# A gate block beside the mLSTM gate rows, column groups for the row split, joint denominators, and squares added on GpSimd

## The edit

- The first gate block (four tiles) is made in `mlstm`, beside the gate rows, into PSUM banks 6 and 7; ScalarE copies it to SBUF beside the turning block, and applies SiLU in `merge1`. `merge1` makes seven gate blocks, and the plan of the ring has the eighth modulation block directly behind the seventh; both are folded at the end.
- The row split writes its four results to four column groups of one bank.
- In the units the arguments of the two context tiles are made by ScalarE, inside the exponential (column as bias); the other two stay on VectorE. The denominators of both token tiles are treated together, the numerators of a unit wait for all outputs of the unit before, and arguments wait for the exponentials.
- In `merge_out` GpSimd adds the eight squares into one tile, and one product with ones sums it over the partitions.

```diff
--- before.py
+++ after.py
@@ -308,7 +308,9 @@
                 self.ends[f"hgrn{half}"] = R.plan(mixed([b for o in (O_HFF, O_HFB, O_HI, O_HQ)
                                                          for b in col_blocks(w1, o + c, 512)]))
             self.ends["mlstm"] = R.plan(mixed(col_blocks(w1, O_MQ, 2048)))
-            self.ends["gates1"] = R.plan(mixed(col_blocks(w1, O_GA, 1024) + col_blocks(w1, O_GB, 3072)))
+            gate_blocks = col_blocks(w1, O_GA, 1024) + col_blocks(w1, O_GB, 3072)
+            self.ends["gates1"] = R.plan(gate_blocks[:1] + mixed(gate_blocks[1:]) + mods[:1])
+            del mods[:1]
             self.ends["merge1"] = R.plan(col_blocks(d["w_branch_a"], 0, D) + col_blocks(d["w_branch_b"], 0, D)
                                          + col_blocks(d["w_out"], 0, D))
             self.ends["experts1"] = R.plan([whole_block(d["w_gate"][0]), whole_block(d["w_up"][0]), whole_block(d["w_gate"][1])])
@@ -1127,7 +1129,8 @@
             @block.tensor
             def _(pe):
                 for g in range(4):
-                    ins = pe.matmul(ps[0:4, g, :], self.ident[0:16, 4 * g:4 * g + 4], mif[0:16, :], start=True, stop=True)
+                    ins = pe.matmul(ps[32 * g:32 * g + 4, 0, :], self.ident[0:16, 4 * g:4 * g + 4], mif[0:16, :], start=True, stop=True,
+                                    skip_group_check=True)
                 ins.then_inc(row_made, 1)
 
             @block.vector
@@ -1135,9 +1138,9 @@
                 dve.wait_ge(row_made, 1)
                 for which, g in ((0, 0), (1, 2)):
                     dst = self.ml_rows[which]
-                    dve.tensor_copy(dst[0:4, 0, :], ps[0:4, g, :])
+                    dve.tensor_copy(dst[0:4, 0, :], ps[32 * g:32 * g + 4, 0, :])
                     for a in (0, CTX):
-                        dve.tensor_copy(dst[0:4, 1, a:a + SEQ], ps[0:4, g + 1, a:a + SEQ][:, ::-1])
+                        dve.tensor_copy(dst[0:4, 1, a:a + SEQ], ps[32 * g + 32:32 * g + 36, 0, a:a + SEQ][:, ::-1])
 
 
     def mlstm(self):
@@ -1154,6 +1157,8 @@
         natem = A.take(2, SEQ)
         mask = A.take(2, 2, SEQ)
         small = A.take(4)
+        self.early_gates = Arena(self.arena_t, self.ml_rows_end - 6 * 2 * TOK - 4 * SEQ, self.ml_rows_end - 6 * 2 * TOK).take(4, SEQ)
+        assert A.at >= self.ml_rows_end >= self.ml_area + 4 * 4 * SEQ + 4 * SEQ + 6 * 2 * TOK
         S = lambda name: self.sem("ml_" + name)
         sv, sa = S("vector_rows"), S("scalar_rows")
         rowsin, turned, mset = S("rows4_loaded"), S("turned"), S("masks_set")
@@ -1163,6 +1168,16 @@
             def _(sp):
                 sp.dma_start(rows4[0:4], d["k_rows4"].rearrange("p (a b) -> p a b", b=P)).then_inc(rowsin, 16)
                 sp.wait_ge(rowsin, 16)
+
+            @block.tensor
+            def _(pe):
+
+                w, used = self.ring.take(pe)
+                for t in range(4):
+                    for k in range(KT):
+                        pe.matmul(ps[:, 6 + t // 2, t % 2 * SEQ:(t % 2 + 1) * SEQ], w[:, k, t * P:(t + 1) * P], self.hT[:, k, CTX:TOK],
+                                  start=k == 0, stop=k == KT - 1)
+                pe.drain().then_inc(used, 1)
 
             @block.gpsimd
             def _(pool):
@@ -1225,6 +1240,11 @@
                         ins = pe.transpose(ps[:, 0, 4 * i:4 * i + 4], natem[0:4, dr, c * P:(c + 1) * P], self.ident[0:4, 0:4])
                 ins.then_inc(turned, 1)
 
+            @block.scalar
+            def _(act):
+                for i in range(2):
+                    act.activation(self.early_gates[:, 2 * i:2 * i + 2, :], ps[:, 6 + i, :].rearrange("p (k t) -> p k t", k=2), ACT.Copy)
+
             @block.vector
             def _(dve):
                 dve.wait_ge(turned, 1)
@@ -1242,7 +1262,7 @@
                 def arguments(u):
                     h, dr = units[u]
                     if u >= 2:
-                        pe.wait_ge(argd, u - 1)
+                        pe.wait_ge(exped, u - 1)
                     pe.matmul(ps[:, u % 2, 0:SEQ], rows4[0:4, h, :], natmu[0:4, dr, :], start=True, stop=True).then_inc(bmade, 1)
                     if dr == 0:
                         if h >= 2:
@@ -1258,7 +1278,7 @@
                     pe.wait_ge(pmask, u + 1)
                     for c in range(2):
                         if u >= 1:
-                            pe.wait_ge(nkept, 2 * u - 1 + c)
+                            pe.wait_ge(nkept, 2 * u)
                         use = tiles[dr, c]
                         for i in use:
                             ins = pe.matmul(ps[:, 6 + c, 0:ML_DV + 1], Pm[u % 2][:, i, c * P:(c + 1) * P], V[:, i, h, :],
@@ -1272,9 +1292,14 @@
 
             @block.scalar
             def _(act):
+
                 for u in range(8):
+                    h, dr = units[u]
                     act.wait_ge(argd, u + 1)
-                    act.activation(arg[u % 2], arg[u % 2], ACT.Exp).then_inc(exped, 1)
+                    for c in range(2):
+                        i = (dr * NC + c) * 4 + h
+                        act.activation(arg[u % 2][:, c, :], ps[:, u % 2, 0:SEQ], ACT.Exp, bias=cols[:, i:i + 1])
+                    act.activation(arg[u % 2][:, 2:4, :], arg[u % 2][:, 2:4, :], ACT.Exp).then_inc(exped, 1)
 
             @block.gpsimd
             def _(pool):
@@ -1286,29 +1311,29 @@
             def _(dve):
                 def outputs(u):
                     h, dr = units[u]
+                    dve.wait_ge(nmade, 2 * u + 2)
+                    em = cols[:, 32 + dr * 8:40 + dr * 8].rearrange("p (c h) -> p c h", h=4)[:, :, h:h + 1]
+                    den, s, n = ps[:, 6:8, ML_DV:ML_DV + 1], small[:, 0:2].unsqueeze(2), 3 * u
+                    dve.scalar_tensor_tensor(s, den, -1.0, em, ALU.mult, ALU.max).then_inc(vd, 1)
+                    dve.wait_ge(vd, n + 1)
+                    dve.tensor_tensor(s, s, den, ALU.max).then_inc(vd, 1)
+                    dve.wait_ge(vd, n + 2)
+                    dve.reciprocal(s, s).then_inc(vd, 1)
+                    dve.wait_ge(vd, n + 3)
                     for c in range(2):
-                        dve.wait_ge(nmade, 2 * u + c + 1)
-                        num, n = ps[:, 6 + c, :], 3 * (2 * u + c)
-                        em = cols[:, 32 + (dr * 2 + c) * 4 + h:33 + (dr * 2 + c) * 4 + h]
-                        den, s = num[:, ML_DV:ML_DV + 1], small[:, c:c + 1]
-                        dve.scalar_tensor_tensor(s, den, -1.0, em, ALU.mult, ALU.max).then_inc(vd, 1)
-                        dve.wait_ge(vd, n + 1)
-                        dve.tensor_tensor(s, s, den, ALU.max).then_inc(vd, 1)
-                        dve.wait_ge(vd, n + 2)
-                        dve.reciprocal(s, s).then_inc(vd, 1)
-                        dve.wait_ge(vd, n + 3)
+                        num = ps[:, 6 + c, 0:ML_DV]
                         r = self.r_all[:, c, h * ML_DV:(h + 1) * ML_DV]
                         if dr == 0:
-                            ins = dve.tensor_scalar(r, num[:, 0:ML_DV], small[:, c:c + 1], None, ALU.mult)
+                            ins = dve.tensor_scalar(r, num, small[:, c:c + 1], None, ALU.mult)
                         else:
-                            ins = dve.scalar_tensor_tensor(r, num[:, 0:ML_DV], small[:, c:c + 1], r, ALU.mult, ALU.add)
+                            ins = dve.scalar_tensor_tensor(r, num, small[:, c:c + 1], r, ALU.mult, ALU.add)
                         ins.then_inc(nkept, 1)
                 for u in range(8):
                     h, dr = units[u]
                     dve.wait_ge(bmade, u + 1)
                     if u >= 2:
                         dve.wait_ge(pmade, u - 1)
-                    for c in range(NC):
+                    for c in range(2, NC):
                         i = (dr * NC + c) * 4 + h
                         ins = dve.tensor_scalar(arg[u % 2][:, c, :], ps[:, u % 2, 0:SEQ], cols[:, i:i + 1], 0.0, ALU.add, ALU.min)
                     ins.then_inc(argd, 1)
@@ -1342,7 +1367,9 @@
 
             @block.tensor
             def _(pe):
-                self.products(pe, [self.feature_tiles(hT, CTX, TOK)] * 8, made, freed, mods=8)
+                self.products(pe, [self.feature_tiles(hT, CTX, TOK)] * 7, made, freed, mods=7)
+                self.mod_at.append(self.ring.pass_by())
+                self.mod_fold(pe)
                 self.mod_fold(pe)
 
             @block.scalar
@@ -1354,9 +1381,11 @@
                 for i in range(2):
                     act.wait_ge(meaned, i + 1)
                     act.activation(ss[i], ss[i], ACT.Sqrt).then_inc(rooted, 1)
-                for t in range(32):
+                for k in range(4):
+                    act.activation(gates[0][:, k, :], self.early_gates[:, k, :], ACT.Silu, bias=self.P_("b_ga")[:, k:k + 1])
+                for t in range(28):
                     act.wait_ge(made, t + 1)
-                    g, k = divmod(t, 8)
+                    g, k = divmod(t + 4, 8)
```

(20 more changed lines are left out.)

## The computation

```python
# mLSTM, 4 heads, two directions, stabilized form, for head h and direction dr:
#   F = cumsum(log_sigmoid(f));  I = i - F;  M = running max of I
#   weights[s, t] = exp(I[s] - M[t]) * (k[s] . q[t])      for s not after t
#   num = sum_s weights * v[s];  den = sum_s weights
#   r[t] += num / max(|den|, exp(-(F + M)[t]))
# merge of the two branches, o (HGRN) and r (mLSTM):
#   ya = norm(o) * silu(h @ w_ga + b_ga);  yb = norm(r) * sigmoid(h @ w_gb + b_gb)
#   y  = (ya @ w_branch_a) * sigmoid(h @ w_g1 + b_g1) + (yb @ w_branch_b) * sigmoid(h @ w_g2 + b_g2)
#   x  = x + g1 * (y @ w_out);  rstd = 1 / sqrt(mean(x * x) + eps)
# modulation: silu(c) @ w_ada + b_ada and silu(c_2) @ w_mod_2 + b_mod_2, 6 vectors of width 1024 each
```

## Baseline

| | |
|---|---|
| time, median of 3 runs | 2357.06 us (2353.69 to 2359.96) |
| the profiled execution | 2359.91 us, span 2358.1 us |
| mean granted clock of TensorE (1 is 2.4 GHz) | 0.931 |
| busy: TensorE products / VectorE / ScalarE / GpSimd | 88% / 34% / 16% / 6% |
| row split (L1130 to L1140) | 559.9 to 569.6 us |
| gate rows (first block of mlstm) | 570.3 to 586.5 us |
| eight units (third block) | 588.7 to 640.9 us |
| gates and modulations (first block of merge1) | 641.7 to 762.7 us |
| merge1b: the sum of squares (L1450) | 16 passes: 8 between products, 0.43 us more per pair; 8 at the end, 862.30 to 864.30 us |

### Its profile

The page is one execution under the profiler, slowest core; times in us unless marked ns, Lnnn a source line. Parts: engine busy times, 40 slices in busy tenths (PEclk is TensorE's granted clock), DMA queues, the critical chain, the costliest instruction groups (busy, mean ns, idle before and its releaser), DMA issues. The chain is left out here.

```text
span 2358.1 us, 26561 instructions
## 1 busy us (share of the span) xinstructions
PE 2075.6 (88%) x10892; PEld 1341.8 (57%) x10892; DVE 806.8 (34%) x1694; ACT 365.8 (16%) x607; POOL 143.7 (6%) x214
## 2 busy tenths in 40 slices
PE   6998998985899988999899899779999789887876
PEld 3477457642688865555555485546888644333332
DVE  4267157466654232111111124676111321111111
ACT  2122023001211021111111211102110201000001
POOL 1004003200100000000000010014000100000000
PEclk8999999997999998999999899889999979989898
DMA  8340250132067458999999932200433689999996
GB/s 323 107 179 1 85 206 8 48 141 108 1 252 275 172 216 344 429 430 431 430 431 429 392 135 78 72 1 12 143 125 125 258 337 429 430 429 429 430 428 272
DMA packets 112075, 564.15 MB, mean 239 GB/s; under 512 B 11037, under 2 KB 17889, under 8 KB 86885
## 3 DMA queue, kind: packets, MB, share of 16 engines
q1 hardware_dynamic: 111566, 562.56, 59.1%
q10 hardware_dynamic: 407, 0.13, 0.0%
HBM read 561.62 MB, written 1.05 MB: 239 GB/s over the span
## 5 line engine op out<-in xcount | busy, mean ns | idle before, releaser
L661 PE MATMUL ps<-arena 128*128 128x256 f32 (+1 forms) x2304 | 638.3, 438 | 25.6 <-PEq L336 14.0
L661 PEld LDWEIGHTS ps<-arena 128*128 128x128 f32 x2304 | 440.1, 192 | 214.9 <-issue 164.6
L2759 PE MATMUL ps<-arena 128*32 128x512 f32 x1024 | 139.3, 665 | 39.6 <-DMA arena<-in_w_e_up 35.5
L2022 PE MATMUL ps<-arena 128*128 128x256 f32 (+1 forms) x448 | 130.0, 451 | 4.1 <-DMA arena<-in_w_in 2.4
L1803 PE MATMUL ps<-arena 128*32 128x512 f32 x1024 | 123.6, 599 | 9.2 <-issue 9.1
L1847 PE MATMUL ps<-arena 128*128 128x256 f32 x512 | 125.7, 401 | 0.7 <-ACT arena L1899 0.7
L601 DVE SCALAR_TENSOR_TENSOR arena<-arena 128x512 f32<-128x512 f32 x168 | 123.8, 751 | 4.6
L2022 PEld LDWEIGHTS ps<-arena 128*128 128x128 f32 x448 | 86.6, 195 | 46.6 <-issue 33.9
L1847 PEld LDWEIGHTS ps<-arena 128*128 128x128 f32 x512 | 99.7, 200 | 15.7 <-ACT arena L1899 1.6
L2759 PEld LDWEIGHTS ps<-arena 128*32 128x32 f32 x1024 | 29.5, 116 | 126.9 <-issue 88.1
L1838 PE MATMUL ps<-arena 128*32 128x512 f32 x512 | 70.7, 624 | 20.7 <-DMA arena<-in_w_down 13.5
(11 more groups left out here) (452 smaller groups left out, 2431.3 us busy)
## 6 DMA issues: line engine op xcount, KB each, us to landing
arena<-in_w_gate SPq DMA_DIRECT2D x34, 2048.0 KB, 30.2
arena<-in_w_in SPq DMA_DIRECT2D x33, 2048.0 KB, 7.8
arena<-in_w_up SPq DMA_DIRECT2D x33, 2048.0 KB, 30.9
arena<-in_w_down SPq DMA_DIRECT2D x32, 2048.0 KB, 28.1
arena<-in_w_e_gate SPq DMA_DIRECT2D x32, 2048.0 KB, 29.1
arena<-in_w_e_up SPq DMA_DIRECT2D x32, 2048.0 KB, 25.2
arena<-in_w_e_down SPq DMA_DIRECT2D x32, 2048.0 KB, 33.0
arena<-in_w_ada SPq DMA_DIRECT2D x12, 2048.0 KB, 8.5
```

What stands on the lines that cost most here:

```text
L661: ins = pe.matmul(self.ps[:, n % NBANK, 0:cols], lhsT(w, k), rhs(w, k), start=k == 0, stop=k == kt - 1)
L2022: ins = pe.matmul(ps[:, n % NBANK, 0:TOK if kind == "b" else SEQ], w[:, k, t % 4 * P:(t % 4 + 1) * P], cols[kind](k), start=k == 0, stop=k ...
L2759: ins = pe.matmul(ps[q * CAP:(q + 1) * CAP, n, :], xe[e // pair % 2][:, 4 * h + q, e % pair * CAP:(e % pair + 1) * CAP], mat(b)[:, q, n * ...
```

## Forecast, written ahead of the run

It took TensorE to fill the gate stage and VectorE to set the units' period of about 5.9 us. Its terms, 9.5 + 5 + 5.5 + 2.6 - 0.5 = 22 us less, gave 2335 us, 2327 to 2345 with 8 chances in 10.

## Timing with the edit

Run time went down by 0.77%.

The changed kernel took 2340.01 us (median of 4 runs, 2337.09 to 2342.33), the kernel before 2356.47 us in the runs beside it: a ratio of 0.9923, 95% interval 0.9906 to 0.9941, or 16.5 us less. The forecast was 22 us less, 2335 us. The profiled execution of the changed kernel has a span of 2339.6 us.

The account below looks back on a forecast made before the run.

Parts of the forecast that it names:

- The moved gate block: In merge1's gates, one 14.06 us block moves beside the row chain: 9 to 10 us gained, 0.5 us lost there.
- The row split in column groups: In the row split, eight passes taking 6.98 us one after the other go to four column groups: 5 us off.
- The units: In the mLSTM units, 4.5 us from shorter periods plus 2 from a warm TensorE less 1 at the end: 5.5 us.
- the first of the three terms: In the units, VectorE's period of about 5.9 us gets 0.6 us shorter a unit, 4.5 us in all.
- The squares: At the merges' ends, one product after a GpSimd addition replaces eight square products: 1.3 us each, 2.6 in all.
- All earlier by the same amount after the merges: Behind the changed stages, barriers stand between stages, so the expert loads start earlier by as much as was gained.
- The way to a slower kernel that the prediction named: In row chain and units, half clock stays: moved block 27 us, units 7.5 us each, kernel 2366 us; slower 0.02.

## Looking back

### Why the prediction was right in sign and range, and too large by a third

The prediction was 22 us less in five terms; measured were 16.5 us less (ratio 0.9923, 0.9906 to 0.9941). The main cause of the gain is the gate block that moved out of a stage which TensorE fills into one where it stood idle. With that part alone undone the kernel took 2354.28 us, 0.9978 of the kernel before (0.9963 to 0.9994); with it 2340.01, 0.9923. By the lengths of the stages the block is worth 6.1 us in merge1 and 3.3 us in mlstm.

1. The moved gate block, forecast to give 9.5 us in merge1, less 0.5 us in the gate rows. The mechanism held: a block is 14.06 us (15.07 with its fold), and the gate rows kept their 16.4 us, so the half microsecond was not lost. The term was mis-sized: merge1's first block became 6.1 us shorter (121.3 to 115.2), which is 15.07 less 1.69 at its start and 7.3 at its end. The prediction saw the two last modulation blocks requested together and a wait of about 5 us more behind the last product (7.3 us were measured), and missed two things. The second sum writes over the row that an earlier fold reads, and that fold stood behind the last gate block: 2.66 us of VectorE's time, gone when the fold was put ahead (the block was then only 0.9 us shorter, as the first of the two loads was ready 1.5 us later). And half clock falls into the first products of the stage: its first two gate blocks took 29.92 us where they took 28.23 before, the first at a granted clock of 0.89. In two of the other kernels with seven gate blocks that did not happen, and merge1's first block was 113.5 us long.

2. The row split in column groups, forecast 5 us. From the first pass to the last copy it took 9.6, 8.2 and 9.6 us in three traces before and 4.0 to 4.9 us after; with one column group put back in the changed kernel 8.2. That is 3.3 to 5.6 us by the clock in the stretch, about as forecast. At the same granted clock of 0.50 the eight passes take 6.98 us in one group and 1.89 us in four. One reading in the prediction was off without harm: the 1024 passes that it took as a model were busy for 123.6 us at 599 ns each, which is a fifth of their own durations and not a quarter. The stage that holds it, mlstm_in, took 135.0 us on average before, 130.4 to 130.8 in five kernels with the column groups (128.5 in the changed kernel's own trace), so I count 4.5 us. The Trainium skill, TensorEngine Tiling (Array Packing), section Performance Considerations, gives fourfold column tiling for a left side of 32 columns (here it has 4). The traces agree, with 1.89 us against 6.98.

3. The units, forecast 5.5 us: 4.5 from a shorter period, 2 from a warm TensorE, less 1 at the end. mlstm became 4.4 us shorter (71.3 to 71.5 before, 67.0 after, the same to 0.1 us in every trace of the changed units). The mechanism held, and the first of the three terms was mis-sized. The period fell from about 5.9 to 5.25 us in the later units (VectorE's products start at 595.92, 606.42 and 616.92 us, two units apart), but the first two periods did not fall: from the first of the eight products to the last it is 40.5 us before and 37.7 after, 2.8 us less and not 4.5. The start gave 1.8 us in the units and 0.5 us in the turning block, and the end cost 0.8 us. With the old units alone put back, mlstm took 69.7 us; with the gate block alone put back 70.3 us, as TensorE then ran the first 20 us of the units at 0.69 of its clock, not 0.91 (0.80 in the kernel before). Counted from the kernel before, the moved block alone is thus worth 1.7 us in mlstm and the new units alone 1.1 us, but together 4.4 us: each makes the other worth more.

4. The squares, forecast 2.6 us for the two merges. This step failed. By the change of the squares each merge is 1.2 us shorter, nearly the 1.3 forecast. But the GpSimd additions leave TensorE with 0.70 us of work in the merge's last 6 us, where it had 2.50, and router1 then begins at half clock. With GpSimd's additions as the only change, router1 took 22.0 us against 20.6 in three traces of the kernel before, route2 19.6 against 16.5 to 18.2, and the kernel 1.0013 of the time before (0.9994 to 1.0031): nothing won. With four unused products in that gap of the changed kernel and all else unchanged, router1 was back at 20.56 us, where six kernels without them had 22.0 to 23.5 us; so TensorE's idle time and not GpSimd's work is the cause there, by one trace. route2 took 19.4 to 19.7 us in all seven traces with the additions on GpSimd and 16.5 or 18.2 us in the four without, and the granted clock of its first 15 us was 0.61 or less, against 0.75 or more. What lowers it there is open: the filling did not help. The Trainium skill, TensorE: Matmul & The Clock Gate, section What's actually happening, says that the full clock has to be released by activity, and that the moment of the switch differs from run to run. The traces agree with both: the clock stayed full with the four products and not without them, and behind the same 0.70 us of products and 3.52 us of waiting router1 took 23.0 us in one kernel and 22.0 in another. Whether the clock falls differs too: with the merge ending alike (2.50 and 2.49 us of products in its last 6) router1 took 20.6 us in three traces of the kernel before and 22.2 us in the changed kernel with the squares back on TensorE.

5. All earlier by the same amount after the merges: held for the expert loads, as far as can be seen. moe1, which streams weights, took 463.0, 467.9 and 467.7 us in the kernel before and 463.2 to 468.7 us in the kernels with the change; its length in one pair of traces (463.0 and 468.5) looked like 5.5 us given back, and is variation. The three stages behind it took back most of it: with them the sum is 881.1, 881.7 and 881.5 us before and 882.4 us after. What makes moe1 vary was not tried.

The terms as measured, 6.1, 4.5, 4.4 and about 0, sum to 15 us. Another 0.7 us, not forecast, came from a granted clock of 0.89 and not 0.82 in the first weight block of the first merge; what is left is within the variation of stages that the change does not touch (setup and gla, 429.0 to 434.3 us).

The way to a slower kernel that the prediction named, half clock through rows and units, did not occur: the granted clock beside the gate rows was 0.90.

### What to carry to other kernels

Work moved into another engine's idle stretch is paid back at its own length minus what now ends last in the stage it left; look there for a buffer whose reader stands behind the last large block. Before taking small products off TensorE at the end of a stage, read the granted clock of the next stage's first products: 2.4 us saved in the two merges were worth nothing, as router1 took 1.4 us more and route2 at least as much (1.4 to 3.1 us). Two changes that meet in one stage can be worth more than the sum of both alone (4.4 us against 1.7 and 1.1), so one of them undone does not tell what it would bring by itself. And before a difference of a few microseconds in an untouched stage is explained, trace the same kernel again and look at the sum with the stages behind it: here that removed the largest false lead.

### What the runs showed of the hardware

The clock can fall in a stretch in which TensorE has no gap longer than 0.2 us: with one fold put ahead of the last gate block, that block took 15.75 us where the block before it took 14.06, right behind a fold of one-column products. Its granted clock was 0.89, that of the block before it 1.00. That the one-column products made it fall was not tried.

```profile
703.85 14.06 PE L663 MATMUL ps<-arena 128*128 128x256 f32 x64
718.02 1.94 PE L617 MATMUL ps<-arena 128*128 128x1 f32 x16
719.82 15.75 PE L663 MATMUL ps<-arena 128*128 128x256 f32 x64
```
